# A hand-scheduled fp32 two-block transformer on one core: LayerNorm variance in columns, retention gain folded into projection rows, low pieces moved

## The chip, the cores and the metric

One core of one Trainium2 chip runs the whole program in one launch. The core has a matrix engine (TensorE, PE), three further compute engines (VectorE or DVE, ScalarE or ACT, GpSimd or POOL) and SyncE (SP), which here issues weight loads. Each engine runs its own program in order; semaphores join them. The metric is the device time of a run in microseconds, and of several runs the median.

## The reference

Two transformer blocks in fp32 over 1024 tokens of width 1024. Only the first block's mixer is touched. Cut to that:

```python
def head_group_mixer(h, positions, w_in, conv_w, conv_b, conv_ln_w, conv_ln_b, ret_gn_w, w_out):
    proj = h @ w_in
    ca, cb, rq, rk, rv, rg = jnp.split(proj, cuts, axis=-1)
    y_conv = conv_module(ca, cb, conv_w, conv_b, conv_ln_w, conv_ln_b)
    y = retention(rq, rk, rv, positions)
    mu = jnp.mean(y, axis=-1, keepdims=True)
    var = jnp.mean(jnp.square(y - mu), axis=-1, keepdims=True)
    y = (y - mu) * lax.rsqrt(var + EPS) * ret_gn_w.reshape(RET_HEADS, RET_DV)
    y_ret = jax.nn.silu(rg.astype(jnp.float32)) * y.reshape(B, S, RET_HEADS * RET_DV)
    merged = jnp.concatenate([y_conv, y_ret], axis=-1).astype(h.dtype)
    return merged @ w_out

def conv_module(a, b, conv_w, conv_b, ln_w, ln_b):
    u = a * jax.nn.sigmoid(b)
    y = ...                       # causal depthwise convolution of 31 taps, 512 channels
    mu = jnp.mean(yf, axis=-1, keepdims=True)
    var = jnp.mean(jnp.square(yf - mu), axis=-1, keepdims=True)
    yn = (yf - mu) * lax.rsqrt(var + EPS) * ln_w + ln_b
    return jax.nn.silu(yn)
```

Retention has 8 heads with keys of 32 and values of 64 columns; queries and keys get a rotary embedding. Behind the mixer come a cross attention to 256 memory rows, a squared-ReLU MLP, and a second block with windowed attention and an expert-choice feed-forward of 16 experts. These make up about seven eighths of the time, and the change leaves them alone.

## The kernel before

**Products.** Every large matrix product takes its operands split in a high and a low part (`w_hi`, `w_lo` of the weights, `act_hi`, `act_lo` of the activations) and adds three products (L469 to L471). A weight block of 512 columns and 1024 rows is loaded raw, and split in four pieces of 128x1024: ScalarE makes the high piece (`split_hi`, L456), VectorE the low one (`split_lo`, L463).

**The head.** The conv projections (T_C) come first, then query and key (T_QK), values (T_V) and gate (T_G), each over eight tiles of 128 tokens. Beside them VectorE works through the angles of the rotary embedding (`angles`, L1695 to L1707), the 31 taps of the convolution on 128x1024 (L1733), one `rope` for each query and key tile (L1761 to L1767), and the low pieces of the next weight block, all in one written order.

**The turns.** Behind T_G stand eight turns, one for each 128 tokens. In a turn TensorE makes transposes (`ret_T`, L2627), scores (`ret_scores`, L2637), key-value products for the state (L2646), and the sums (`ret_sum`, L2660 and L2664). ScalarE copies transposed queries and keys (`ret_copy`, L1147 and L1151) and squares the result (L1208). VectorE masks scores (L1827), updates the state (L1837), gates (L1819) and reduces (L1843). GpSimd decays keys and queries (L901, L928).

**The LayerNorm of the conv branch** runs beside the turns, on channels in partitions and tokens in columns, in two halves `h` of 512 tokens. ScalarE squares the centred values (L1168). VectorE adds the four channel groups of a half (`add_groups`, L1804 and L1805). TensorE multiplies by an all-ones matrix (`ln_var_sum`, L2686), so that each of 128 partitions holds the variance of 512 tokens. ScalarE takes the root of 128x512 (L1172), VectorE the reciprocal of 128x256 four times (L1864, turns 0 to 3), and GpSimd scales (`ln_scale`, L908, turns 1 to 4).

**The gain.** GpSimd multiplies each tile of the gate by `ret_gn_w` (`gate_gained`, L917), once a turn. The output projection (T_WO, blocks B_WO and B_WO + 1) reads w_out unscaled. The high pieces of its first block are made in turns 0 to 3, the low ones in turns 3, 4, 5 and 7.

Of the kernel before, what the change touches and what calls it, by code (L numbers as in the profile page):

```python
# [22 lines left out]
F32 = mybir.dt.float32  # L23
# [77 lines left out]
def build(nc, x, mem, positions, norm_mix_w, w_in, conv_w, conv_b, conv_ln_w, conv_ln_b, ret_gn_w, w_out,  # L101
# [36 lines left out]
    VT = at("vectors_T", [P, 4, 37], F32, o); o += 608  # L138
# [38 lines left out]
    VEC = at("vector_rows", [37, 512], F32, O_T + 1088)  # L177
# [4 lines left out]
    GNW = at("ret_gn_row", [P, 512], F32, o); o += 2048  # L182
    YSQ = at("ret_squares", [P, 512], F32, o); o += 2048
    SDL = at("conv_ln_rstd", [P, S], F32, o); o += 4096
    KZ = at("ret_k_decayed", [P, 2, 256], F32, o); o += 2048
# [120 lines left out]
    with ExitStack() as stack:  # L306
# [137 lines left out]
        def split_hi(b, width=512, js=range(4)):  # L444


            for j in js:
# [3 lines left out]
                if b >= 1 and j < 3:  # L451
                    nc.scalar.wait_ge(w_used, 3 * (b - 1) + j + 1 - (3 * SUMS if b >= B_I2 - 1 else 0))
                elif b >= 1:

                    nc.scalar.wait_ge(acc_ready, LAST[b - 1] + 1)
                nc.scalar.activation(WH[:, 2 * j:2 * j + 2, 0:width], raw[:, half, 2 * (j % 2):2 * (j % 2) + 2, 0:width],  # L456
                                     ACT.Copy).then_inc(w_hi, 1)

        def split_lo(b, width=512, js=range(4)):

            for j in js:
                nc.vector.wait_ge(w_hi, pieces_before(b) + j + 1)
                nc.vector.tensor_tensor(WL[:, 2 * j:2 * j + 2, 0:width],  # L463
# [10 lines left out]
        LNB = BK[5], BK[7]  # L474

# [204 lines left out]
        def residual_dve(b, n0, ni, gain_count, loaded=None, beside=None):  # L680
# [32 lines left out]
        warm, first_gain = sem("first_operand_set_then_ln_groups_added"), sem("first_gain_in")  # L713
# [10 lines left out]
        ret_gg, ret_in, ret_rs = sem("ret_gate_gained"), sem("ret_consts_in"), sem("ret_rstd")  # L724
        ln_mean, ln_d, ln_sq, ln_var, ln_sd, ln_rstd, ln_yn, ln_silu, ln_hi, ln_lo = (
            sem("ln_" + s) for s in ("mean_then_hidden_sums", "d_then_w_sums", "sq_then_ada_hi", "var_then_ada_lo", "sd", "rstd", "yn", "silu", "hi", "lo"))
# [7 lines left out]
        u_sum, w_sum, SUM0 = ln_mean, ln_d, 2  # L734
# [135 lines left out]
        def _(pool):  # L870
# [13 lines left out]
            row(SINK[:, :], sink_2[0], vec_in)  # L884
            for v in range(2):
# [7 lines left out]
            pool.wait_ge(acc_ready, T_G + 8)  # L893
            pool.dma_start(RC[:, :], rconsts[:, RX:RPERS]).then_inc(ret_in, 16)
            row(GNW[:, :], ret_gn_w, ret_in)
# [8 lines left out]
            def ln_scale(h, cs):  # L904
                pool.wait_ge(ln_rstd, 2 * h + 2)
# [10 lines left out]
            def gate_gained(t):  # L916
                pool.tensor_tensor(G[:, t, :], G[:, t, :], GNW[:, :], ALU.mult).then_inc(ret_gg, 1)  # L917

            k_decayed(0)
            k_decayed(1)  # L920
            pool.wait_ge(ret_in, 64)
            gate_gained(0)
            for t in range(NT):
                if t + 1 < NT:
# [2355 lines left out]
```

## Time and profile before

| | |
|---|---|
| three runs | 2458.54, 2469.12, 2470.46 us; median 2469.12 |
| profiled execution | 2463.76 us, of which the span is 2462.2 |
| mean granted clock of TensorE | 0.99 of full |
| TensorE busy | 2395.3 us, 97% |
| VectorE, ScalarE, GpSimd busy | 71%, 46%, 9% |
| first V product, first output-projection product | 160.17 us, 300.57 us |

Times in the profile count from the start of the span. "Busy" is the union of an engine's instructions; TensorE's weight loads (PEld) overlap its multiplications. A row of waits names the engine and operation that ended a wait, with total, count and longest. In a timeline row the numbers are start and duration, and a wait ahead of the row stands in brackets. A granted clock of 1.00 is 2.4 GHz and 0.50 is 1.2 GHz; a mean over a window lies between them.

### The profile page before, as it was taken

What the parts mean: (1) busy time and instruction counts of PE and PEld (TensorE: products, weight loads), DVE (VectorE), ACT (ScalarE), POOL (GpSimd) and SP (SyncE); (2) the same over time, 40 slices, a digit from 0 to 9 for tenths busy, and PEclk for the clock granted to TensorE, in tenths of its full rate; (3) what the DMA queues carried; (4) which work ended last, traced back from release to release, by engine and by line L of the source; (5) the groups of instructions that cost most, each with busy time, mean ns of one, the idle gap of its engine ahead of it and who ended that gap; (6) DMA issues with size and microseconds to landing.
All of it is one profiled execution on the core that took longest, in us unless ns stands there. A gap on an engine that the chain in (4) does not pass through costs nothing.

```text
span 2462.2 us, 31226 instructions
## 1 busy us (share of the span) xinstructions
PE 2395.3 (97%) x11980; PEld 1967.7 (80%) x11980; DVE 1752.0 (71%) x2188; ACT 1140.0 (46%) x1631; POOL 226.2 (9%) x232
## 2 busy tenths in 40 slices
PE   9999899999999999999999999999999999999996
PEld 7878788889888878888888898766786888888884
DVE  7999834324348986786676943577358999999987
ACT  4324624424243343333334420466154877777765
POOL 1000710000000011001100100000113211101100
PEclk9999999999999999999999999999998999999998
DMA  4111221301113224223321410100248999999996
GB/s 157 69 43 35 73 98 43 138 34 44 35 52 100 81 86 137 103 69 102 128 103 35 153 62 18 52 18 18 94 164 330 365 383 386 403 395 393 395 386 238
DMA packets 116319, 370.28 MB, mean 150 GB/s; under 512 B 6309, under 2 KB 15701, under 8 KB 116208
## 3 DMA queue, kind: packets, MB, share of 16 engines
q1 hardware_dynamic: 94832, 293.63, 31.4%
q0 software_dynamic: 21376, 75.12, 9.5%
q8 instruction: 77, 1.26, 0.2%
q14 instruction: 34, 0.28, 0.0%
HBM read 343.50 MB, written 25.26 MB: 150 GB/s over the span
## 4 chain that ended last, share of the span: by engine, by line
PE 83%; DVE 11%; issue 2%; ACT 2%; DMA 1%; POOLq 0%; SPq 0%; POOL 0%; DVEq 0%; ACTq 0%
PE banks L469 20%; PE banks L471 20%; PE banks L470 20%; DVE conv_out L1733 4%; PE banks L2859 4%; PE banks L2861 4%; PE banks L2860 4%; PE banks L3062 1%; PE banks L578 1%; PE banks L2802 1%; PE banks L2769 1%; DVE expert_w_lo L2422 1%; PE banks L3029 1%; DVE w_lo L463 1%; PE banks L2995 1%
## 5 line engine op out<-in xcount | busy, mean ns | idle before, releaser
L2422 DVE TENSOR_TENSOR expert_w_lo<-expert_w,expert_w_hi 128x2048 fp32r<-128x2048 f32 x189 | 426.9, 2287 | 28.9 <-ACT expert_w_hi L1566 27.5
L1566 ACT ACTIVATE expert_w_hi<-expert_w 128x2048 fp32r<-128x2048 f32 x192 | 366.6, 1918 | 153.2 <-PE banks L471 128.9
L469 PE MATMUL banks<-act_hi,w_hi 128*128 128x512 f32 x960 | 375.3, 391 | 0.2 <-DVE act_lo L592 0.2
L471 PE MATMUL banks<-act_hi,w_lo 128*128 128x512 f32 x960 | 373.7, 389 | 0.0
L470 PE MATMUL banks<-act_lo,w_hi 128*128 128x512 f32 x960 | 373.6, 389 | 0.0
L469 PE MATMUL banks<-w_hi,act_hi 128*128 128x512 f32 (+1 forms) x640 | 247.0, 386 | 7.5 <-DVE w_lo L463 5.3
L471 PE MATMUL banks<-w_hi,act_lo 128*128 128x512 f32 (+1 forms) x640 | 243.6, 381 | 0.0
L470 PE MATMUL banks<-w_lo,act_hi 128*128 128x512 f32 (+1 forms) x640 | 243.4, 380 | 0.0
L469 PEld LDWEIGHTS banks<-act_hi,w_hi 128*128 128x128 f32 x960 | 180.3, 188 | 38.7 <-issue 1.4
L471 PEld LDWEIGHTS banks<-act_hi,w_lo 128*128 128x128 f32 x960 | 180.2, 188 | 37.8
L470 PEld LDWEIGHTS banks<-act_lo,w_hi 128*128 128x128 f32 x960 | 180.3, 188 | 37.2
L469 PE MATMUL banks<-expert_w_hi,expert_rows_T_hi 128*128 128x512 f32 x512 | 201.8, 394 | 3.6 <-DVE expert_w_lo L2422 3.0
L471 PE MATMUL banks<-expert_w_hi,expert_rows_T_lo 128*128 128x512 f32 x512 | 200.2, 391 | 0.0
L470 PE MATMUL banks<-expert_w_lo,expert_rows_T_hi 128*128 128x512 f32 x512 | 199.9, 390 | 0.0
L456 ACT ACTIVATE w_hi<-w_raw 128x1024 fp32r<-128x1024 f32 x96 | 99.9, 1060 | 177.9 <-PE banks L471 177.8
L463 DVE TENSOR_TENSOR w_lo<-w_raw,w_hi 128x1024 fp32r<-128x1024 f32 x96 | 119.5, 1268 | 86.2 <-ACT w_hi L456 84.0
L2859 PE MATMUL banks<-w_hi,part_hi 128*128 128x512 f32 x392 | 152.5, 389 | 0.0
L2860 PE MATMUL banks<-w_lo,part_hi 128*128 128x512 f32 x392 | 152.5, 389 | 0.0
L2861 PE MATMUL banks<-w_hi,part_lo 128*128 128x512 f32 x392 | 152.5, 389 | 0.0
L1733 DVE SCALAR_TENSOR_TENSOR conv_out<-conv_in,vectors_T,conv_out 128x1024 f32<-128x1024 f32 (+1 forms) x138 | 148.6, 1140 | 3.4 <-ACT conv_out L1109 2.9
L469 PEld LDWEIGHTS banks<-w_hi,act_hi 128*128 128x128 f32 x640 | 121.2, 189 | 31.2 <-issue 5.4
L471 PEld LDWEIGHTS banks<-w_hi,act_lo 128*128 128x128 f32 x640 | 121.1, 189 | 23.2
(474 smaller groups left out, 4397.8 us busy)
## 6 DMA issues: line engine op xcount, KB each, us to landing
expert_w<-in_w_gate SPq DMA_DIRECT2D x32, 2048.0 KB, 11.5
expert_w<-in_w_up SPq DMA_DIRECT2D x32, 2048.0 KB, 11.3
expert_w<-in_w_down SPq DMA_DIRECT2D x32, 2048.0 KB, 11.0
ada_w<-in_w_ada POOLq DMA_DIRECT2D x48, 512.0 KB, 4.3
w_raw<-in_mlp_up_w SPq DMA_DIRECT2D x16, 1024.0 KB, 6.0
w_raw<-in_mlp_down_w SPq DMA_DIRECT2D x16, 1024.0 KB, 5.2
w_raw<-in_w_in SPq DMA_DIRECT2D x10, 1024.0 KB, 5.4
w_raw<-in_w_in SPq DMA_DIRECT2D x18, 512.0 KB, 6.1
```

What stands on the lines that cost most here:

```text
L456: nc.scalar.activation(WH[:, 2 * j:2 * j + 2, 0:width], raw[:, half, 2 * (j % 2):2 * (j % 2) + 2, 0:width], ACT.Copy).then_inc(w_hi, 1)
L463: nc.vector.tensor_tensor(WL[:, 2 * j:2 * j + 2, 0:width], raw[:, j // 2, 2 * (j % 2):2 * (j % 2) + 2, 0:width], WH[:, 2 * j:2 * j + 2, 0: ...
L469: nc.tensor.matmul(o_, lh, rh, start=start, stop=False)
L470: nc.tensor.matmul(o_, lh, rl, start=False, stop=False)
L471: return nc.tensor.matmul(o_, ll, rh, start=False, stop=stop)
L578: m = nc.tensor.transpose(BK[4 + q % banks][:, c * P:(c + 1) * P], (XN[:, i % 2, :] if src is None else src)[:, k * P:(k + 1) * P], IDN)
L1566: act.activation(EWH[ring][:, 2 * j:2 * j + 2, :], EW[slot][:, 2 * j:2 * j + 2, :], ACT.Copy).then_inc(w_hi, 1)
L1733: dve.scalar_tensor_tensor(out=dst, in0=src, scalar=VT[:, c, j:j + 1], in1=dst, op0=ALU.mult, op1=ALU.add).then_inc(conv_n, 1)
L2422: dve.tensor_tensor(EWL[slot][:, c, :], EW[slot][:, c, :], EWH[ring][:, c, :], ALU.subtract).then_inc(w_ready, 1)
L2859: pe.matmul(o_, h, WH[:, w, :], start=fresh and kk == 0, stop=False, skip_group_check=True)
L2860: pe.matmul(o_, h, WL[:, w, :], start=False, stop=False, skip_group_check=True)
L2861: m = pe.matmul(o_, l, WH[:, w, :], start=False, stop=kk == 1, skip_group_check=True)
```

## The change

1. `angles` works on cosine and sine together: 13 steps, ten of them on 256 columns, for 24 of 128.
2. `rope` makes two products of 512 columns and two sums, for four products of 256 and two sums.
3. `ret_gn_w` becomes the 38th of the vectors that are loaded as rows and transposed to columns. The splits of the retention half of w_out multiply by it: ScalarE makes two 512-column copies with a scale for one of 1024, VectorE two scalar-tensor-tensor steps for one subtraction. `gate_gained`, its row and its semaphore go.
4. The variance is made as a column of tokens: `ln_var_sum` takes the squares as stationary operand and one column of ones as the moving one, 16 products a half. ScalarE takes one root, VectorE one reciprocal, of 128x8. `ln_rstd_row` spreads a column back into rows of 512 by four products with the identity (after the sums of turns 2 and 3), ScalarE copies each row (`ln_row`, turns 3 and 4), and GpSimd scales in turns 3 to 6.
5. The order is rewritten: high pieces of B_WO before the turns and in turns 0 to 2, low pieces in turns 0 to 2 and 7, the first query copy ahead of the squares; the state starts as a copy.

```diff
+                if b in (B_WO, B_WO + 1) and half == 1:
+                    for k in (2 * j, 2 * j + 1):
+                        i_ = nc.scalar.activation(WH[:, k, 0:width], raw[:, half, k % 4, 0:width], ACT.Copy, scale=VT[:, k - 4, 37:38])
...
+                if b in (B_WO, B_WO + 1) and j >= 2:
+                    for k in (2 * j, 2 * j + 1):
+                        i_ = nc.vector.scalar_tensor_tensor(out=WL[:, k, 0:width], in0=raw[:, 1, k % 4, 0:width], scalar=VT[:, k - 4, 37:38],
+                                                            in1=WH[:, k, 0:width], op0=ALU.mult, op1=ALU.subtract)
...
-                    gate_gained(t + 1)
                 if t + 2 < NT - 1:
                     k_decayed(t + 2)
-                if 1 <= t < 5:
-                    ln_scale((t - 1) // 2, (2 * ((t - 1) % 2), 2 * ((t - 1) % 2) + 1))
+                if 3 <= t < 7:
+                    ln_scale((t - 3) // 2, (2 * ((t - 3) % 2), 2 * ((t - 3) % 2) + 1))
...
+                if t in (3, 4):
+                    ln_row(t - 3)
+                if t < 3:
+                    split_hi(B_WO, js=(t + 1,))
...
-                dve.tensor_tensor(tmp[0], ps[:, :, 0, :], co, ALU.mult)
-                dve.tensor_tensor(tmp[1], ps[:, :, 1, :], si, ALU.mult)
-                dve.tensor_tensor(tmp[2], ps[:, :, 0, :], si, ALU.mult)
-                dlink(dve.tensor_tensor(tmp[3], ps[:, :, 1, :], co, ALU.mult))
+                for n, product in enumerate((by_cos, by_sin)):
+                    i_ = dve.tensor_tensor(product, pairs, CS1[:, n, t, :].unsqueeze(1).to_broadcast([P, 32, 16]), ALU.mult)
...
             def ln_var_sum(h):
-                pe.wait_ge(ln_sum, LN0 + h + 3)
-                pe.matmul(LNB[h][:, :], ONESM, SQ[:, 0, h * 512:(h + 1) * 512], start=True, stop=True).then_inc(ln_var, 1)
+                pe.wait_ge(ln_sq, h + 1)
+                for w in range(4 * h, 4 * h + 4):
+                    for c in range(4):
+                        m = pe.matmul(VCB[:, w:w + 1], SQ[:, c, tok(w)], ONESM[:, 0:1], start=(c == 0), stop=(c == 3), skip_group_check=True)
+                m.then_inc(ln_var, 1)
+
+            def ln_rstd_row(h):
+                pe.wait_ge(ln_sum, LN0 + 3)
+                for w in range(4):
+                    m = pe.matmul(RSB[h][:, w * P:(w + 1) * P], SDC[:, 4 * h + w:4 * h + w + 1].to_broadcast([P, P]), IDN,
+                                  start=True, stop=True, skip_group_check=True)
+                m.then_inc(ln_mean, 1)
...
-            ln_var_sum(0)
             pe.wait_ge(acc_act, freed(T_G + 6)[1])
             ret_scores(0)
             ret_T(1)
-            ln_var_sum(1)
+            pe.wait_ge(acc_act, freed(T_G + 7)[1])
+            ln_var_sum(0)
             for t in range(NT):
...
                 ret_sum(t)
+                if t == 0:
+                    ln_var_sum(1)
+                if t in (2, 3):
+                    ln_rstd_row(t - 2)
```

TensorE's order from the last gate product into turn 1, in the kernel before (the row of 128x512 with `conv_squares` is the variance sum of a half):

```order
L2686 MATMUL banks<-conv_squares,consts_sb 128x512
L2637 MATMUL banks<-ret_q_pairs,ret_qk_T 128x256 x4
L2627 MATMUL banks<-consts_sb,ret_qk 128x128 x4
L2686 MATMUL banks<-conv_squares,consts_sb 128x512
L2627 MATMUL banks<-consts_sb,ret_qk 128x128 x4
L2637 MATMUL banks<-ret_q_pairs,ret_qk_T 128x256 x4
L2646 MATMUL banks<-ret_v,ret_k_decayed 32x64 x8
L2664 MATMUL banks<-ret_v,ret_scores 128x64 x8
```

The same place in the changed kernel:

```order
L2650 MATMUL banks<-ret_q_pairs,ret_qk_T 128x256 x4
L2640 MATMUL banks<-consts_sb,ret_qk 128x128 x4
L2701 MATMUL banks<-consts_sb,conv_squares 128x1 x16
L2640 MATMUL banks<-consts_sb,ret_qk 128x128 x4
L2650 MATMUL banks<-ret_q_pairs,ret_qk_T 128x256 x4
L2659 MATMUL banks<-ret_v,ret_k_decayed 32x64 x8
L2677 MATMUL banks<-ret_v,ret_scores 128x64 x8
L2701 MATMUL banks<-consts_sb,conv_squares 128x1 x16
```

The first variance sum moved behind the first scores and the second transposes, the second one behind the sums of turn 0, and each is 16 products now.

VectorE's order in turns 0 to 2 of the kernel before, from the masks of turn 1:

```order
L1827 TENSOR_TENSOR ret_scores<-banks,ret_mask 128x2x256 x2
L1864 RECIPROCAL conv_ln_rstd<-conv_ln_rstd 128x256
L1837 SCALAR_TENSOR_TENSOR ret_state<-ret_state,ret_columns,banks 128x256 x2
L1819 TENSOR_TENSOR ret_gate<-banks,ret_gate 128x512
L1843 TENSOR_REDUCE ret_stats<-ret_squares 128x8
L1827 TENSOR_TENSOR ret_scores<-banks,ret_mask 128x2x256 x2
L1864 RECIPROCAL conv_ln_rstd<-conv_ln_rstd 128x256
L1837 SCALAR_TENSOR_TENSOR ret_state<-ret_state,ret_columns,banks 128x256 x2
```

In the changed kernel, from the masks of turns 0 and 1:

```order
L1841 TENSOR_TENSOR ret_scores<-banks,ret_mask 128x2x256 x4
L474 TENSOR_TENSOR w_lo<-w_raw,w_hi 128x1024
L1851 COPY ret_state<-banks 128x512
L1833 TENSOR_TENSOR ret_gate<-banks,ret_gate 128x512
L1860 TENSOR_REDUCE ret_stats<-ret_squares 128x8
L1841 TENSOR_TENSOR ret_scores<-banks,ret_mask 128x2x256 x2
L474 TENSOR_TENSOR w_lo<-w_raw,w_hi 128x1024
L1854 SCALAR_TENSOR_TENSOR ret_state<-ret_state,ret_columns,banks 128x256 x2
L1833 TENSOR_TENSOR ret_gate<-banks,ret_gate 128x512
L1860 TENSOR_REDUCE ret_stats<-ret_squares 128x8
L1841 TENSOR_TENSOR ret_scores<-banks,ret_mask 128x2x256 x2
L1881 RECIPROCAL conv_ln_rstd_col<-conv_ln_rstd_col 128x8
```

Between masks and state, where a 128x256 reciprocal stood in each turn, a low piece of w_out stands now, and one reciprocal of 128x8 is left in turn 2.

## Rows read from the trace of the kernel before

**Rows 1.** page, section 1, and one group of section 5 (busy us, mean ns)

```profile
PE 2395.3 (97%) x11980; PEld 1967.7 (80%) x11980; DVE 1752.0 (71%) x2188; ACT 1140.0 (46%) x1631; POOL 226.2 (9%) x232
...
L456 ACT ACTIVATE w_hi<-w_raw 128x1024 fp32r<-128x1024 f32 x96 | 99.9, 1060 | 177.9 <-PE banks L471 177.8
```

**Rows 2.** waits of TensorE, 0 to 330 us (total us, times, longest)

```profile
PE banks L469 <- DVE w_lo L463: 5.0, 2, 4.8
...
PE banks L2646 <- DVE ret_state L1837: 3.5, 2, 3.2
...
PE banks L2637 <- ACT ret_q_pairs L1151: 1.0, 2, 0.8
...
PE banks L2686 <- DVE conv_squares L1805: 0.8, 1, 0.8
...
PE banks L2627 <- ACT ret_q_pairs L1151: 0.6, 1, 0.6
```

**Rows 3.** timeline, VectorE, first 159 us (start, duration)

```profile
41.08 0.23 DVE L1695 TENSOR_SCALAR rope_tmp<-angle 128x128 f32<-128x128 f32 x1
...
114.65 0.68 DVE L1716 TENSOR_TENSOR conv_in<-banks,conv_out 128x512 f32<-128x512 f32 x1
...
126.02 0.42 DVE L1761 TENSOR_TENSOR rope_tmp<-banks,cos_sin 128x256 f32<-128x256 f32 x1
...
158.81 4.62 DVE L463 TENSOR_TENSOR w_lo<-w_raw,w_hi 128x1024 fp32r<-128x1024 f32 x4
```

**Rows 4.** timeline, TensorE, ends of two projections

```profile
111.46 0.39 PE L471 MATMUL banks<-act_hi,w_lo 128*128 128x512 f32 x1
...
160.17 0.77 PE L469 MATMUL banks<-w_hi,act_hi 128*128 128x512 f32 x1 [4.80 <-DVE w_lo L463]
```

**Rows 5.** timeline, TensorE, one turn, and key-value products

```profile
266.43 0.61 PE L2627 MATMUL banks<-consts_sb,ret_qk 128*128 128x128 f32 x4
...
269.44 1.89 PE L2664 MATMUL banks<-ret_v,ret_scores 128*128 128x64 f32 x16
...
271.17 0.61 PE L2627 MATMUL banks<-consts_sb,ret_qk 128*128 128x128 f32 x4
...
290.33 0.43 PE L2646 MATMUL banks<-ret_v,ret_k_decayed 128*32 128x64 f32 x16 [0.24 <-DVE ret_state L1837]
```

**Rows 6.** timeline, VectorE, in the turns

```profile
270.26 1.74 DVE L1864 RECIPROCAL conv_ln_rstd<-conv_ln_rstd 128x256 f32<-128x256 f32 x1
...
275.00 4.87 DVE L463 TENSOR_TENSOR w_lo<-w_raw,w_hi 128x1024 fp32r<-128x1024 f32 x1
...
292.77 2.62 DVE L1868 TENSOR_TENSOR conv_lo<-conv_squares,conv_hi 128x2048 fp32r<-128x2048 f32 x1 [0.20 <-ACT conv_hi L1182]
```

**Rows 7.** timeline, GpSimd, in the turns

```profile
277.53 1.27 POOL L917 TENSOR_TENSOR ret_gate<-ret_gate,ret_gn_row 128x512 f32<-128x512 f32 x1
```

**Rows 8.** timeline, TensorE, the old sum and the router

```profile
256.23 1.02 PE L2686 MATMUL banks<-conv_squares,consts_sb 128*128 128x512 f32 x2
...
1795.50 1.86 PE L3081 MATMUL banks<-router_w,router_in_T 128*128 128x16 f32 x16
...
1836.25 4.12 PE L3081 MATMUL banks<-router_w,router_in_T 128*128 128x16 f32 x32
```

**Rows 9.** timeline, ScalarE, the last turns

```profile
287.61 0.58 ACT L1147 ACTIVATE ret_qk_T<-banks 128x512 f32<-128x512 f32 x1
```

**Rows 10.** windows (busy PE, PEld, DVE, ACT, POOL; PEclk, DMA share, GB/s)

```profile
254.00:294.00 40.00, 34.97 (x348) 28.60 (x349) 38.24 (x51) 25.82 (x44) 34.86 (x34) 1.00 0.11 37
...
296.00:298.00 2.00, 1.73 (x5) 1.38 (x6) 2.00 (x4) 0.56 (x2) 0.29 (x1) 0.60 0.00 0
...
298.00:301.00 3.00, 3.00 (x19) 2.96 (x18) 1.70 (x3) 0.20 (x1) 0.00 (x0) 0.70 0.38 89
...
340.00:400.00 60.00, 60.00 (x294) 50.22 (x293) 34.70 (x46) 25.84 (x44) 0.00 (x0) 1.00 0.14 46
...
1838.00:1841.00 3.00, 3.00 (x21) 3.00 (x22) 2.42 (x9) 1.83 (x4) 0.61 (x2) 0.71 0.97 302
```

More of the change, by code:

```diff
@@ L474, in build @@
         LNB = BK[5], BK[7]
+        RSB = BK[5], BK[3]
+        VCB = BK[3]
         def back_bank(t):
@@ L892, in _ @@
             pool.wait_ge(ret_in, 32)
-            pool.wait_ge(acc_ready, T_G + 8)
+            pool.wait_ge(acc_ready, T_G + 6)
             pool.dma_start(RC[:, :], rconsts[:, RX:RPERS]).then_inc(ret_in, 16)
-            row(GNW[:, :], ret_gn_w, ret_in)
             def k_decayed(t):
@@ L1190, in _ @@
                 gate_silu(t)
+            act.wait_ge(ret_in, 32)
+            ret_copy(0)
             ln_square(0)
@@ new lines, in angles @@
+                a = ANK[:, :, :, :].rearrange("p n t f -> p n (t f)")
+                kk = RT[:, 0:2, 0:128]
+                angle = ANG[:, :, :].rearrange("p t f -> p (t f)")
+                both = angle.unsqueeze(1).to_broadcast([P, 2, 128])
+                dve.tensor_scalar(kk[:, 0, :], angle, float(1 / TWO_PI), 0.25, ALU.mult, ALU.add)
+                dlink(dve.tensor_scalar(kk[:, 1, :], angle, float(1 / TWO_PI), 0.0, ALU.mult, ALU.add))
+                dlink(dve.tensor_scalar(kk, kk, MAGIC, None, ALU.add))
@@ new lines, in angles @@
+                dlink(dve.tensor_scalar(kk, kk, MAGIC, None, ALU.subtract))
+                dlink(dve.scalar_tensor_tensor(out=a, in0=kk, scalar=-c1, in1=both, op0=ALU.mult, op1=ALU.add))
+                dlink(dve.scalar_tensor_tensor(out=a, in0=kk, scalar=-c2, in1=a, op0=ALU.mult, op1=ALU.add))
+                dlink(dve.scalar_tensor_tensor(out=a, in0=kk, scalar=-c3, in1=a, op0=ALU.mult, op1=ALU.add))
+                dlink(dve.tensor_scalar(a[:, 0, :], a[:, 0, :], float(np.pi / 2), None, ALU.add))
@@ L1708, in angles @@
+                dlink(dve.tensor_scalar(kk, a, float(1 / TWO_PI), MAGIC, ALU.mult, ALU.add))
+                dlink(dve.tensor_scalar(kk, kk, MAGIC, None, ALU.subtract))
+                dlink(dve.scalar_tensor_tensor(out=a, in0=kk, scalar=-TWO_PI, in1=a, op0=ALU.mult, op1=ALU.add))
+                dlink(dve.tensor_scalar(a, a, 3.1415925, None, ALU.min))
+                dlink(dve.tensor_scalar(a, a, -3.1415925, None, ALU.max))
                 dve.tensor_copy(POSF[:, 0:1], POS[:, 0:1]).then_inc(trig, 1)
@@ L1835, in ret_state_new @@
                 dve.wait_ge(ret_state, t + 1)
+                if t == 0:
+                    dve.tensor_copy(STATE[:, :, :], KVB[:, :].rearrange("p (g n) -> p g n", g=2)).then_inc(ret_state, 1)
+                    return
                 for g in range(2):
@@ L1860, in ln_center, with ln_recip @@
                                   ALU.subtract).then_inc(ln_d, 1)
-            def ln_recip(q):
-                dve.wait_ge(ln_sd, q // 2 + 1)
-                dve.reciprocal(SDL[:, q * 256:(q + 1) * 256], SDL[:, q * 256:(q + 1) * 256]).then_inc(ln_rstd, 1)
+            def ln_recip():
+                dve.wait_ge(ln_sd, 1)
+                dve.reciprocal(SDC[:, :], SDC[:, :]).then_inc(ln_sum, 1)
             def ln_low(h):
@@ L1871, in _ @@
             ln_center(1)
-            for h in range(2):
-                dve.wait_ge(ln_sq, h + 1)
-                add_groups(SQ, h)
             ret_mask(0)
-            ln_recip(0)
             for t in range(NT):
```

101 lines of the change are left out of this document (44 added, 57 removed).

## The prediction

> **What bounds the kernel now.** I read the page first: TensorE is busy 97% of the span, VectorE 71%, ScalarE 46%, GpSimd 9% [rows 1]. So an edit pays only by time that TensorE does not wait, or work that TensorE no longer does; a half-idle engine made faster gives nothing by itself. Next I read TensorE's waits up to 330 us, the stretch that holds every place the diff touches [rows 2]. Two are large: 4.8 us at the first product of the V projection, for a low piece of weights, and 3.2 us inside the turns, for the retention state. Three are small (1.0, 0.8 and 0.6 us, the 1.0 in two waits), and come from the first query copies and the old variance sums. Everything that can be won by ending waits is in this list.
>
> **The head: angles and ropes.** The 4.8 us end with VectorE's four-piece split, which starts at 158.81 because VectorE reaches it late, behind conv taps and ropes [rows 3]. VectorE runs without a gap from the angles to there, so what it saves earlier moves that start. The angles lose 11 of 24 linked steps. A 128-column step takes 0.23 [rows 3], so about 2 us go, the steps on 256 columns being somewhat longer. But little of this reaches 158.81: VectorE passes the block-2 split on the way, and that split's last piece needs a buffer that the last conv product (111.46 + 0.39) frees [rows 4]. From there one ScalarE piece of 1.06 [rows 1] and one VectorE piece of 4.62/4 = 1.16 [rows 3] follow: 114.1, with the hand-overs 114.2, where VectorE went on at 114.65 before. So the angles give 0.45 of their 2.
>
> A rope was four products of 256 columns and two sums; now it is two products of 512 and two sums. A 256-column one takes 0.42, a 512-column one 0.68 [rows 3]: 2 x 0.68 against 4 x 0.42 is 0.32 less. Successive VectorE rows overlap by some 0.08, and net of that the gain is about 0.12. I take 0.12 (bounds 0.12 and 0.32), seven times before 158.81: 0.85. Together **-1.3**: the first V product moves from 160.17 [rows 4] to about 158.9, and the two projections behind it, which TensorE leads, carry that on to the turns.
>
> **The turns: what is taken away.** One turn of TensorE is 4.74 us from transpose to transpose, without a hole [rows 5], and VectorE fills the same time. The 3.2 us come from VectorE: a split that takes 1.16 elsewhere took 4.87 at 275.00, and it ended 1.0 after GpSimd's gate product of 277.53 + 1.27 [rows 6, 7]. The state update behind it was late, and TensorE's state product waited. The change moves that split to turn 0, two others to turns 1 and 2, deletes the four 1.74 us reciprocals [rows 6] whose places they take, and deletes the gate products from GpSimd. Thus a VectorE turn loses 1.74 and gains 1.16 (or a scaled pair, whose nearest row is 2 x 0.68), and GpSimd's rate scaling begins only in turn 3. I count the waits of 3.2, 1.0, 0.8 and 0.6 as gone except 0.3 of the 1.0, which is seen in a late turn: **-5.3**. The two old sums go too: two pairs last 1.02 [rows 8], 0.85 without the tail that overlaps what follows: **-1.7**.
>
> **The turns: what is added.** Each half's variance is now 16 products with a 128x128 stationary operand and one moving column. A plain fp32 product shows as two load-and-multiply pairs (the retention sums, 8 products, are x16), so that is 32 pairs, twice. No row has one moving column. From above: the router's 16 moving columns take 1.86 for 16 pairs [rows 8], 0.116 each; 128 columns by 64 take 1.89/16 = 0.118 [rows 5]. From below: a 32-column stationary operand, 0.43/16 = 0.027 [rows 5]. I take 0.11, since the 16- and the 64-column rows agree, which says that the load and not the moving width sets it, and the new pairs load 128 columns like them: 64 x 0.11 = **+7.0** (bounds 1.7 and 7.5). The Trainium skill, "TensorE: Matmul & The Clock Gate", section "Back-to-back issue gap", gives a floor of about 25 ns between matmuls of 1 to 64 columns; the router's 0.116 does not reach that floor, and by it the term would be 1.6 us.
>
> The two row broadcasts are 8 pairs each with 128 columns: 16 x 0.11 = **+1.8**. ScalarE copies a row of 512 in turns 3 and 4, at 0.58 [rows 9]; the second sits ahead of a query copy that TensorE needs, about **+0.5** (bounds 0 and 0.6). The square root and the reciprocal now work on eight columns; they lie in turns 1 and 2 on engines with room, and their readers come a turn later: 0. The scaled splits of block 6 and its two extra ScalarE instructions lie under 60.00 busy of 60 us of TensorE [rows 10]: 0; without that cover they would cost some 0.3 a piece. The extra row of gains is a small early load, needed by nobody until the vectors are transposed: 0. Turns: -5.3 - 1.7 + 7.0 + 1.8 + 0.5 = **+2.3**.
>
> **The clock.** Over 254 to 294 us TensorE has its full clock though it idles 5 of 40 us, the 3.2 us hole included [rows 10]. At the turns' end it falls to 0.60 for 2 us and 0.70 for 3: 2 x 0.4 + 3 x 0.3 = 1.7 lost [rows 10]. And it falls without any idle in the router: 1838 to 1841, busy 3.00 of 3.00 with 16-column pairs, clock 0.71 [rows 10], 32 such pairs taking 4.12 where 16 took 1.86 [rows 8]. The new bursts are 32 pairs with narrower moving operands still. I take one such fall for each burst, at 1.7: **+3.3**. The fall at the turns' end exists today and stays.
>
> **Sum.** 2463.76 (the profiled execution; its span is 2462.2) - 1.3 + 2.3 + 3.3 = **2468**. The profiled execution lies 5.4 below the median of the runs, 2469.12, which spread over 12 us; so 0.5% (12.3 us) is about what can be told from no change.
>
> **Rivals.**
> (a) The clock holds through the bursts, as it held through the 3.2 us hole: 2463.8 - 1.3 + 2.3 = 2464.8. The first V product takes 0.77 against 0.39 [rows 4], a fall after 4.8 us of idle; should the shorter hole of 3.5 avoid that too, another 1.6 go, and it is 2463. For it speaks the 1.00 of the turns; against it the router.
> (b) Pairs with one moving column cost what the 32-column ones do: 64 x 0.027 = 1.7 instead of 7.0, and no time for a fall: 2459.5. Against it stands that the router gained nothing from its narrow operand.
> (c) VectorE is held again, now in turn 6, where its low piece of 2048 columns runs beside GpSimd's rate scaling and gate scaling, which now stand back to back. The hold of 275.00 cost 4.87 - 1.16 = 3.7; with the last query's wait up to 5. Against it: the same low piece took 2.62 at 292.77 beside GpSimd [rows 6]. About 2472. The Trainium skill, "SBUF — State Buffer", section "🔬 SBUF: two separate sides", has VectorE and GpSimd share a port pair that one holds for a whole instruction; by it the hold would be one GpSimd instruction, 1.27, and the row of 275.00 shows three times that.
> (d) The other side: the clock falls in the first burst and does not return before the wide products of the output projection, some 40 us later, since the second burst and the turns' small products follow. Each us at half clock costs 0.5: +20, so 2463.8 + 1.0 + 20 = 2485. It is slower by over 0.5% from some 23 us at half clock. Against it: the turns hold 1.00 today with these products.
>
> **Chances.** Forecast 0.40, (a) 0.28, (b) 0.12, (c) 0.08, (d) 0.07, and 0.05 for what I do not see. The likeliest case alone spans 2463 to 2473. The range of **2456 to 2480** takes in (a), (b) and (c) and half of the spread of runs, and leaves (d) out. Slower: most of (d), some of (c) and of the unseen, 0.11. Faster: it needs 2451.5, eight below (b), so only a part of (b) and the unseen, 0.07. Same: 0.82.
>
> **What the changed profile should show.** The first V product near 158.9. Two runs of 32 pairs with one moving column, some 3.5 us each at full clock and longer at a low one; a clock below 1.00 beside each. No state wait of 3 us; low pieces in turns 0 to 2 near 1.16. The output projection's first product 4.3 us later than now. Wrong would make it: bursts under 1 us (b), clock 1.00 throughout (a), a low piece above 4 us in turn 6 (c), or turns of 8 us (d).

## The result and the profile after

Eight runs of each kernel gave a median of 2475.91 us (2470.03 to 2478.24) after and 2468.72 (2458.54 to 2471.33) before. The ratio on record is 1.0045, with a 95% interval of 1.003 to 1.0059; the two medians alone give 1.0029. The change made the kernel slower, by 0.3 to 0.45%. The forecast was 2468 and no difference to be told. Its range held the time by its width, not by its terms, and its direction was not that of the result.

The profiled execution of the changed kernel took 2470.03 us, its fastest of the eight; the span is 2468.4, 6.2 above that of before. Its mean granted clock was 0.986 of full, that of the other seven 0.984 to 0.987, against 0.99 in the profiled execution of before. From its page:

```profile
PE 2406.4 (97%) x12056; PEld 1981.0 (80%) x12056; DVE 1738.4 (70%) x2156; ACT 1142.0 (46%) x1636; POOL 213.8 (9%) x224
```

Against [rows 1], TensorE has 11 us more of busy time, so what was lost is work or a slower clock at least as much as waiting. TensorE's waits up to 340 us, to be read against [rows 2]:

```profile
PE banks L2673 <- issue: 4.6, 1, 4.6
...
PE banks L480 <- DVE w_lo L474: 4.1, 2, 3.9
...
PE banks L2650 <- ACT ret_q_pairs L1160: 0.8, 1, 0.8
```

The state wait of 3.2 us and the variance sums' waits are gone. A wait of 4.6 us stands in front of the cross product of the last turn (L2673). Its releaser isn't named; VectorE's rows below show it. In the kernel before, the same wait was 1.84:

```profile
296.27 1.91 PE L2660 MATMUL banks<-ret_state,ret_q_decayed 128*128 128x256 f32 x4 [1.84 <-issue]
```

The first V product starts at 159.26 (160.17 before [rows 4]). TensorE in time order, from the first burst to the output projection (L2701 is a variance burst, L2640 the transposes that open a turn, L2707 a row broadcast, L480 at 309.16 the first output-projection product):

```profile
252.49 3.63 PE L2701 MATMUL banks<-consts_sb,conv_squares 128*128 128x1 f32 x32
...
259.81 5.67 PE L2701 MATMUL banks<-consts_sb,conv_squares 128*128 128x1 f32 x32
265.34 1.09 PE L2640 MATMUL banks<-consts_sb,ret_qk 128*128 128x128 f32 x4
...
272.85 0.61 PE L2640 MATMUL banks<-consts_sb,ret_qk 128*128 128x128 f32 x4
...
277.51 1.11 PE L2707 MATMUL banks<-consts_sb,conv_ln_rstd_col 128*128 128x128 f32 x8
278.46 0.60 PE L2640 MATMUL banks<-consts_sb,ret_qk 128*128 128x128 f32 x4
...
304.05 2.05 PE L2673 MATMUL banks<-ret_state,ret_q_decayed 128*128 128x256 f32 x4 [4.58 <-issue]
...
309.16 0.77 PE L480 MATMUL banks<-w_hi,conv_hi 128*128 128x512 f32 x1
```

The first burst takes 3.63 us, as the forecast has it, and the second, with the same 32 pairs, 5.67. The transposes behind it take 1.09 where a full clock gives 0.61: the clock has fallen inside the second burst. The windows show it (busy PE, PEld, DVE, ACT, POOL; granted clock, DMA share, GB/s):

```profile
256.00:260.00 4.00, 4.00 (x48) 3.36 (x48) 2.27 (x3) 1.44 (x3) 1.30 (x2) 1.00 0.00 0
260.00:264.00 4.00, 4.00 (x26) 4.00 (x26) 2.33 (x4) 1.54 (x2) 0.00 (x0) 0.65 0.00 0
264.00:268.00 4.00, 4.00 (x19) 3.22 (x19) 0.00 (x0) 0.60 (x1) 0.00 (x0) 0.50 0.00 0
268.00:272.00 4.00, 4.00 (x33) 3.10 (x29) 2.42 (x3) 2.39 (x4) 0.61 (x1) 0.57 0.02 6
272.00:276.00 4.00, 4.00 (x45) 3.26 (x43) 2.90 (x6) 2.95 (x6) 1.34 (x2) 1.00 0.73 260
...
300.00:304.00 4.00, 0.00 (x0) 0.00 (x0) 4.00 (x4) 1.59 (x3) 1.01 (x2) 0.77 0.00 0
304.00:308.00 4.00, 3.95 (x15) 3.63 (x15) 3.66 (x6) 0.00 (x0) 0.00 (x0) 0.50 0.12 11
308.00:312.00 4.00, 4.00 (x14) 3.42 (x14) 1.28 (x2) 2.54 (x4) 2.29 (x5) 0.50 0.90 294
```

TensorE is busy 4.00 of 4.00 us from 256 on, and yet has 0.65, 0.50 and 0.57 of its clock. There is a second low stretch behind the hole, from 300 to 312. Before, the turns' end cost 5 us at 0.60 and 0.70 [rows 10]. Who made the hole is seen on VectorE and on GpSimd at the end of turn 6:

```profile
298.11 5.05 DVE L1885 TENSOR_TENSOR conv_lo<-conv_squares,conv_hi 128x2048 fp32r<-128x2048 f32 x1 [0.86 <-ACT conv_hi L1195]
303.09 0.86 DVE L1854 SCALAR_TENSOR_TENSOR ret_state<-ret_state,ret_columns,banks 128x256 f32<-128x256 f32 x2
```

```profile
296.48 2.53 POOL L921 TENSOR_TENSOR conv_out<-conv_out,conv_ln_rstd 128x512 f32<-128x512 f32 x2
298.95 2.06 POOL L927 TENSOR_TENSOR ret_gate<-ret_gate,ret_stats 128x512 f32<-128x512 f32 x2
```

VectorE's low piece starts at 298.11 and takes 5.05 where the same piece took 2.62 before [rows 6]. It ends 2.15 after GpSimd's scaling ended (298.95 + 2.06), and the state that TensorE needs stands behind it, at 303.09. So it looks like the hold of 275.00 [rows 6, 7] at another place: a VectorE piece that stands still until the GpSimd instructions beside it are done. In the kernel before it was GpSimd that stood still here; its gate scaling took 4.09 for two:

```profile
292.20 4.09 POOL L914 TENSOR_TENSOR ret_gate<-ret_gate,ret_stats 128x512 f32<-128x512 f32 x2
```

A good place to compare kernels is the first score product of the cross attention, some 220 us after the turns. Of the change only scaled splits of w_out lie between, and TensorE is busy 168.5 of the 170 us from 330 to 500 in both kernels. In every profile the difference to the kernel before that stands at 316 us still stands at 772, within 0.1 us. The product, before and after:

```profile
523.71 1.89 PE L2769 MATMUL banks<-x_k_T,x_q_T 128*128 128x256 f32 x8
```

```profile
533.78 1.89 PE L2796 MATMUL banks<-x_k_T,x_q_T 128*128 128x256 f32 x8
```

So 10.1 us were lost in the stretch that was changed. The 6.2 of the span are less: 1.75 are won back between 1572 and 1788 us, where the clock of this profile is 1.00 over 1600 to 1780 and that of before 0.99, and 1.9 later. No edit lies there, and the clock of such stretches differs from one execution to the next. In the table, times of that product:

| kernel | first score product, us | against the first profile of before |
|---|---|---|
| before, first and second profile | 523.71, 524.94 | 0, +1.2 |
| changed | 533.78 | +10.1 |
| e1, 64 moving columns | 529.54 | +5.8 |
| e2, short bursts | 521.95 | -1.8 |
| e3, GpSimd waits | 532.39 | +8.7 |
| e4, state first | 533.23 | +9.5 |
| e5, gain alone on before | 520.20 | -3.5 |
| e6, new end of turn 6 | 532.50 | +8.8 |
| e7, short bursts and new end | 518.29 | -5.4 |
| e8, 64 columns and new end | 522.88 | -0.8 |
| e9, parts 1 to 3 on before | 518.72 | -5.0 |

### The profile page after: what moved, and what is told of

Its sections match the earlier page's. It is cut to its first block, busy times and chain, and to the rows that moved or that the text cites. A ratio compares the mean times of both kernels' runs of the same rounds, so it can differ in the third digit from the quotient of the medians.

```text
span 2468.4 us, 31341 instructions
## 1 busy us (share of the span) xinstructions
PE 2406.4 (97%) x12056; PEld 1981.0 (80%) x12056; DVE 1738.4 (70%) x2156; ACT 1142.0 (46%) x1636; POOL 213.8 (9%) x224
## 4 chain that ended last, share of the span: by engine, by line
PE 85%; DVE 10%; ACT 2%; issue 2%; DMA 1%; POOLq 0%; SPq 0%; POOL 0%; DVEq 0%; ACTq 0%
PE banks L480 20%; PE banks L482 20%; PE banks L481 20%; PE banks L2886 4%; PE banks L2888 4%; PE banks L2887 4%; DVE conv_out L1751 4%; PE banks L3089 1%; PE banks L591 1%; PE banks L2829 1%; PE banks L2796 1%; DVE expert_w_lo L2435 1%; PE banks L3056 1%; DVE w_lo L474 1%; PE banks L3022 1%
## 5 line engine op out<-in xcount | busy, mean ns | idle before, releaser
L480 PE MATMUL banks<-act_hi,w_hi 128*128 128x512 f32 x960 | 375.3, 391 | 0.2 <-DVE act_lo L605 0.2
L480 PE MATMUL banks<-w_hi,act_hi 128*128 128x512 f32 (+1 forms) x640 | 246.1, 385 | 6.7 <-DVE w_lo L474 4.4
L480 PEld LDWEIGHTS banks<-act_hi,w_hi 128*128 128x128 f32 x960 | 180.2, 188 | 38.8 <-issue 1.4
L480 PE MATMUL banks<-expert_w_hi,expert_rows_T_hi 128*128 128x512 f32 x512 | 202.1, 395 | 2.5 <-DVE expert_w_lo L2435 1.9
L474 DVE TENSOR_TENSOR w_lo<-w_raw,w_hi 128x1024 fp32r<-128x1024 f32 x92 | 110.7, 1227 | 87.1 <-ACT w_hi L461 85.1
L480 PEld LDWEIGHTS banks<-w_hi,act_hi 128*128 128x128 f32 x640 | 120.8, 189 | 30.3 <-issue 4.5
```

What stands on the lines that cost most here:

```text
L474: nc.vector.tensor_tensor(WL[:, 2 * j:2 * j + 2, 0:width], raw[:, j // 2, 2 * (j % 2):2 * (j % 2) + 2, 0:width], WH[:, 2 * j:2 * j + 2, 0: ...
L480: nc.tensor.matmul(o_, lh, rh, start=start, stop=False)
```

## The experiments

The theory after the result: two things lost the time. The clock falls in the bursts, because their moving operand is one column; and at the end of turn 6 the low piece is held by GpSimd, which makes a hole and a second low stretch. Rivals: the falls come from many short pairs with 128-column loads, whatever they move; and the hole comes from a late high piece.

**e1: 64 moving columns.** The sums are written 64 times over, and one is read.

```diff
-                        m = pe.matmul(VCB[:, w:w + 1], SQ[:, c, tok(w)], ONESM[:, 0:1], ...
+                        m = pe.matmul(VCB[:, 64 * w:64 * w + 64], SQ[:, c, tok(w)], ONESM[:, 0:64], ...
```

> The changed kernel with the variance products moving 64 equal columns of ones instead of one (64 columns of each sum are written, one is read). Theory A: the clock falls in the second burst because its moving operand is one column wide; then pairs still cost 0.11 (3.5 to 3.8 us a burst), the clock stays at 1.00 through 250 to 290 us, and the output projection begins some 5 us earlier than the 309.2 of the changed kernel, near 304. Rival B: it falls because 64 weight loads of 128 columns with short products follow each other within a few us, whatever the products' width; then the second burst takes 5 to 6 us again and the projection begins near 309.

Measured: ratio 1.0019 (1.0006 to 1.0032) to the kernel before, all ten runs within 2465.9 to 2468.2 us. TensorE's two bursts, and the window that holds the second:

```profile
252.39 3.68 PE L2701 MATMUL banks<-consts_sb,conv_squares 128*128 128x64 f32 x32
...
259.70 3.74 PE L2701 MATMUL banks<-consts_sb,conv_squares 128*128 128x64 f32 x32
```

```profile
260.00:264.00 4.00, 4.00 (x37) 3.83 (x38) 2.22 (x4) 1.53 (x3) 0.00 (x0) 1.00 0.00 0
```

The loads are the same, a pair costs 0.115 to 0.117 (0.113 in the changed kernel's first burst), and the clock stays at 1.00; the projection's first product is at 304.27. That decides for the narrow operand against the rival, in this place: 32 pairs with one column let the clock fall, 32 with 64 columns don't, at the same price. The hole of 4.6 us is there as in the changed kernel.

**e2: short bursts.** VectorE adds the four channel groups of the squares, as before, ahead of and behind the first masks; then 4 products a half suffice.

```diff
             ln_center(1)
+            dve.wait_ge(ln_sq, 1)
+            add_groups(SQ, 0)
             ret_mask(0)
+            dve.wait_ge(ln_sq, 2)
+            add_groups(SQ, 1)
...
-                    for c in range(4):
-                        m = pe.matmul(VCB[:, w:w + 1], SQ[:, c, tok(w)], ONESM[:, 0:1], start=(c == 0), stop=(c == 3), ...
+                    m = pe.matmul(VCB[:, w:w + 1], SQ[:, 0, tok(w)], ONESM[:, 0:1], start=True, stop=True, ...
```

> The changed kernel with the four channel groups of the squares added on VectorE first (two adds for each half, as the kernel before did), so that each half's variance needs 4 products instead of 16. If the bursts are what was lost: 8 pairs in about 1.0 us each, 5.3 us less on TensorE, no fall of the clock between 256 and 272 (another 5), so the output projection begins near 299 instead of 309.2, and the time falls by 7 to 10 us. Rival: the additions on VectorE (4 us ahead of turn 0) delay the first masks and TensorE waits for them; then only 5 us or less are won.

Measured: ratio 1.0004 (0.9993 to 1.0015). The first output-projection product is at 297.55, 11.6 us earlier than in the changed kernel. TensorE:

```profile
252.76 0.95 PE L2704 MATMUL banks<-consts_sb,conv_squares 128*128 128x1 f32 x8
254.34 0.66 PE L2644 MATMUL banks<-consts_sb,ret_qk 128*128 128x128 f32 x4 [0.63 <-ACT ret_q_pairs L1160]
...
258.19 1.00 PE L2704 MATMUL banks<-consts_sb,conv_squares 128*128 128x1 f32 x8
...
292.92 1.56 PE L2677 MATMUL banks<-ret_state,ret_q_decayed 128*128 128x256 f32 x4 [2.57 <-issue]
```

Each burst takes 1.0 with its tail, and the one new wait among them is 0.63 us for a query copy. So 16 products for each half were the dear part of the change, by their own time (48 pairs fewer at 0.11 are 5.3 us) and by the clock (4.8, worked out below). The hole at the end is 2.57 here, 2.0 shorter, and the low clock behind it is still there. The edit doesn't touch that end. What differs is which engine stands still there, VectorE's low piece or GpSimd's gate scaling, which now takes 4.08 for two instead of 2.06:

```profile
289.00 3.04 DVE L1885 TENSOR_TENSOR conv_lo<-conv_squares,conv_hi 128x2048 fp32r<-128x2048 f32 x1 [0.86 <-ACT conv_hi L1195]
```

```profile
289.86 4.08 POOL L927 TENSOR_TENSOR ret_gate<-ret_gate,ret_stats 128x512 f32<-128x512 f32 x2
```

So 2.0 of the 11.6 us are not shown to be won by the short bursts.

**e3: GpSimd waits for the low piece** before it scales gate tiles 2 and 3.

```diff
                 if t in (5, 6):
+                    if t == 6:
+                        pool.wait_ge(ln_lo, 1)
                     ret_scale(2 * t - 10)
```

> The changed kernel with GpSimd's gate scaling of tiles 2 and 3 waiting until VectorE's low piece of turn 6 is done. Hold theory: that low piece took 5.05 us because GpSimd's scaling ran beside it to 301.0; without it, it takes 2.2 to 2.7, TensorE's wait ahead of the last sum falls from 4.6 to about 2.1, and the projection begins 2.5 to 4 us earlier. Rival: the low piece is late because its high piece on ScalarE is late (ready 298.1), and is slow by itself; then it takes about 5 again and the wait stays above 4.

Measured: one execution, 2471.46 us. VectorE's low piece, and GpSimd's rate scaling (its gate scaling now follows at 304.13):

```profile
301.00 3.04 DVE L1887 TENSOR_TENSOR conv_lo<-conv_squares,conv_hi 128x2048 fp32r<-128x2048 f32 x1 [0.86 <-ACT conv_hi L1197]
```

```profile
299.39 2.50 POOL L921 TENSOR_TENSOR conv_out<-conv_out,conv_ln_rstd 128x512 f32<-128x512 f32 x2
```

The piece takes 3.04 and the hole is 2.57 instead of 4.58. It still ends 2.15 after the last GpSimd instruction beside it (299.39 + 2.50), so it isn't slow by the lateness of the high piece alone. But this one execution doesn't show what the edit is worth: e2, without it, has the same 3.04 and 2.57. And the projection's first product is at 309.23, not earlier. The first scores stood 1.35 us later already (a clock of 0.83 instead of 0.91 over 150 to 170 us), and here the clock fell at the end of the first burst too (the transposes behind it took 1.09 us), which cost another 1.55.

**e4: state first.** Two lines of VectorE change places.

```diff
-                    elif t == 6:
-                        ln_low(0)
                     ret_state_new(t)
+                    if t == 6:
+                        ln_low(0)
```

> The changed kernel with VectorE's last state update ahead of the low piece of turn 6 instead of behind it. Theory: the 4.6 us wait ahead of the last sum is for this state, so it falls below 0.7; the low piece is then still held or not, and TensorE may wait for it (0 to 3 us) ahead of the projection, which begins near 304 to 306 with a shorter low clock; 3 to 6 us less than the changed kernel. Rival: the same wait reappears whole ahead of the projection (above 4 us), and the time is unchanged within 1 us.

Measured: ratio 1.0056 (1.0034 to 1.0077), no better than the changed kernel. TensorE's waits:

```profile
PE banks L480 <- DVE act_lo L1868: 3.9, 1, 3.9
...
PE banks L2673 <- issue: 0.2, 1, 0.2
```

The state's wait is 0.2, but the projection now waits 3.9 for the activations' low parts, which stand behind the low piece, the gate and a weight piece in VectorE's order. The rival is right: the wait has moved behind the last sum. The low piece took 3.68 and ended, once more, 2.15 after GpSimd's scaling beside it.

**e5: the gain alone**, on the kernel before: part 3 of the change and nothing else.

```diff
-                    gate_gained(t + 1)
...
-            row(GNW[:, :], ret_gn_w, ret_in)
...
+            pool.dma_start(VEC[37:38, :], ret_gn_w.rearrange("(a n) -> a n", a=1)).then_inc(vec_in, 16)
...
+                if b in (B_WO, B_WO + 1) and j >= 2:
```

> The kernel before with part 3 of the change alone: the retention gain in the rows of w_out, GpSimd's eight gate products gone, all else (the old variance, the low pieces in turns 3 to 5 and 7) as before. Theory: the 3.2 us wait for the state in turn 4 came from VectorE's low piece standing beside GpSimd's work; with the gate products gone GpSimd's chain is 1.3 us shorter in each turn, so the low piece there takes 1.2 to 2.5 instead of 4.9 and the wait is below 1; the output projection begins 2 to 4 us earlier than in the kernel before. Rival: the low piece is then held by the rate scaling (2.5 us for two) instead, and 1 to 3 us of the wait stay.

Measured: ratio 0.9974 (0.9961 to 0.9986): faster. VectorE's low piece in its turn 3, behind which stands the state that TensorE needs in turn 4, and TensorE's waits for the state:

```profile
275.65 1.30 DVE L474 TENSOR_TENSOR w_lo<-w_raw,w_hi 128x1024 fp32r<-128x1024 f32 x1
```

```profile
PE banks L2665 <- issue: 1.2, 1, 1.2
PE banks L2651 <- DVE ret_state L1842: 1.2, 1, 1.2
```

The piece takes 1.30 instead of 4.87, and turn 4 has no wait; a wait of 1.2 stands in turn 6 instead, so theory and rival both have a part. That the gain's edit ended the hold of 4.87 isn't shown: e10 has none either, without the edit. The wait ahead of the last sum is 1.2 where it was 1.84, and there the clock now stays at 1.00, up to 308 us.

**e6: another end of turn 6**, after e3 and e4.

```diff
+                if t == 6:
+                    pool.wait_ge(ln_lo, 1)
                 if 3 <= t < 7:
                     ln_scale((t - 3) // 2, (2 * ((t - 3) % 2), 2 * ((t - 3) % 2) + 1))
...
+            def low_part(cs, last):
+                i_ = dve.tensor_tensor(half(CL, 0)[:, cs], half(SQ, 0)[:, cs], half(CH, 0)[:, cs], ALU.subtract)
+                if last:
+                    i_.then_inc(ln_lo, 1)
...
-                        ln_low(0)
+                        dve.wait_ge(ln_hi, 1)
+                        low_part(slice(0, 2), False)
                     ret_state_new(t)
+                    if t == 6:
+                        low_part(slice(2, 4), True)
+                        ret_c(0)
+                        ret_c(1)
                 else:
                     split_lo(B_WO, js=(3,))
-                    ret_c(0)
-                    ret_c(1)
```

> The changed kernel with another order at the end of turn 6: VectorE does half of the low piece, then the state, then the other half and the first two activation low parts, and only then gate, reduction and weight low piece; GpSimd begins its last rate and gate scaling when that low piece is done. Variance bursts unchanged. Theory: neither the state nor the activations are late, the 4.6 us hole ahead of the last sum is below 0.7, no other wait takes its place, the clock holds there, and from 330 us on everything stands 5 to 7 us earlier than in the changed kernel (about 10 us behind the kernel before becomes 3 to 5). Rival, after the run with the state first: a wait of 2 us or more appears ahead of the projection again.

Measured: ratio 1.0007 (0.9993 to 1.002), against 1.0045 of the change. The waits at the end are 0.8 and 1.0 instead of 4.6, and the clock there is 1.00. At the first score product only 1.3 us of it are seen. The profiled execution has a longer low stretch in the bursts:

```profile
256.00:260.00 4.00, 4.00 (x33) 2.85 (x32) 0.27 (x1) 0.87 (x2) 0.00 (x0) 0.51 0.00 0
...
264.00:268.00 4.00, 4.00 (x20) 4.00 (x20) 1.85 (x3) 1.46 (x2) 0.00 (x0) 0.50 0.00 0
...
272.00:276.00 4.00, 4.00 (x29) 2.66 (x26) 2.39 (x3) 2.55 (x5) 0.61 (x1) 0.50 0.02 4
304.00:308.00 4.00, 3.24 (x27) 2.93 (x25) 4.00 (x7) 2.72 (x5) 1.54 (x2) 1.00 0.01 2
```

From 256 to 276 us TensorE was busy all the time at half its clock, twice as long as in the changed kernel's profile. The position of one execution could not settle this run; e8 does.

**e7: short bursts and the new end.** The edits of e2 and e6 together.

> The same order at the end of turn 6, with the variance bursts of 8 pairs (channel groups added on VectorE first). Theory: the two repairs add up. The run with the short bursts stood 1.8 us ahead of the kernel before at 330 us; without its 2.6 us hole and the low clock that follows it, 5 to 8 us ahead; the ratio to the kernel before is 0.997 to 0.999. Rival: with TensorE early, VectorE's added work in turns 0 to 2 or ScalarE's copies become the next wait, and the gain over the short bursts alone is below 2 us.

Measured: ratio 0.9967 (0.9954 to 0.998), median 2458.60 us, nine runs within 2457.4 to 2460.7. The two repairs add up, though the end is worth 3.7 us here (521.95 - 518.29), since the hole of e2 was the shorter one. TensorE's remaining waits in the turns:

```profile
PE banks L2704 <- DVE act_lo L1870: 1.0, 1, 1.0
PE banks L2664 <- ACT ret_q_pairs L1162: 0.8, 1, 0.8
PE banks L2687 <- issue: 0.8, 1, 0.8
PE banks L2654 <- ACT ret_q_pairs L1162: 0.6, 1, 0.6
```

It beats both kernels: the changed one by some 17 us, the one before by less, since that one's median was 2467.36 in this comparison and 2461.01, 2460.95 and 2468.72 in the others.

**e8: 64 columns and the new end.** The edits of e1 and e6 together.

> The changed kernel with both 64 moving columns in the variance products and the other order at the end of turn 6. It prices the end alone, with the clock of the bursts held: against the run with 64 columns, which stood 5.8 us behind the kernel before at 330 us. Theory: the hole ahead of the last sum was 4.6 us and the low clock behind it cost 2 to 3 us more, against some 1.8 us of short waits in the new order, so at 330 us it stands 0.5 us ahead to 1.5 us behind the kernel before, and the low clock of 20 us in the run with the new end alone was the bursts', not the end's: here the clock is 1.00 from 250 to 300 us. Rival: the new end itself lets the clock fall; then it is below 1.00 somewhere in 250 to 300 again and at least 3 us stay.

Measured: ratio 1.0 (0.9988 to 1.0011). The windows of the second burst and of the end:

```profile
260.00:264.00 4.00, 4.00 (x38) 4.00 (x38) 2.68 (x4) 1.54 (x2) 0.00 (x0) 1.00 0.00 0
296.00:300.00 4.00, 4.00 (x27) 3.63 (x27) 4.00 (x7) 1.86 (x5) 3.13 (x3) 1.00 0.01 2
```

The clock is 1.00 in all of 250 to 308 us. The end alone is worth 529.54 - 522.88 = 6.7 us: 2.8 of waits (4.6 against 0.8 and 1.0), the rest what the low clock behind the old hole cost. That the low stretch of e6 was the bursts' is shown by this pair, with one profile of each.

**e9: parts 1 to 3 on the kernel before.** To the edit of e5 come the angles and the ropes of the change, whose core is:

```diff
-                dlink(dve.tensor_tensor(tmp[3], ps[:, :, 1, :], co, ALU.mult))
+                for n, product in enumerate((by_cos, by_sin)):
+                    i_ = dve.tensor_tensor(product, pairs, CS1[:, n, t, :].unsqueeze(1).to_broadcast([P, 32, 16]), ALU.mult)
```

> The kernel before with parts 1 to 3 of the change (angles, ropes, gain folded), and the old variance and order. Theory: the parts are additive, so 0.9 us at the head on top of the run with the gain alone (3.5 us ahead of the kernel before at 330 us): 4 to 5 us ahead there, ratio to the kernel before 0.996 to 0.998. Rival: an earlier head meets later squares on VectorE, and TensorE waits 0.5 us or more longer at the variance sums; then no more than 3.5 us.

Measured: ratio 0.9984 (0.9972 to 0.9996), median 2458.27; 5.0 us ahead at the first score product, 1.5 more than e5. The kernel before ran at 2460.95 in this comparison and at 2467.36 in that of e5 and e7, so the three ratios are not to be ranked; the medians of e5, e7 and e9 are within 1.4 us of each other.

**e10: the kernel before once more**, with no edit.

> The kernel before, unchanged, profiled once more, since its runs spread over 14 us where the runs of other orders spread over 3 to 4. Theory: the spread is the clock's; this execution differs from the first profile (2463.8 us) only where the granted clock is low, by half of the difference in low time: at the V projection (about 160 us), at the turns' end (about 297) and about the router (1840 to 1890). Rival: the waits of the turns themselves differ (the 3.2 us for the state is absent or longer), so that the spread is the hold's.

Measured: 2465.07 us. VectorE's low piece of turn 4, and TensorE's wait for the state:

```profile
275.71 1.73 DVE L463 TENSOR_TENSOR w_lo<-w_raw,w_hi 128x1024 fp32r<-128x1024 f32 x1
```

```profile
PE banks L2646 <- DVE ret_state L1837: 0.8, 1, 0.8
```

The 4.87 and the 3.2 of the first profile are not there: the piece takes 1.73, turn 4 has no wait, and the 0.8 stands in turn 6. This time it was GpSimd that stood still, 3.50 for two rate scalings that took 2.50 in the first profile:

```profile
275.07 3.50 POOL L908 TENSOR_TENSOR conv_out<-conv_out,conv_ln_rstd 128x512 f32<-128x512 f32 x2
```

Against that, the clock was low for longer at the V projection (0.83 over 150 to 170 us, 0.91 in the first profile) and at the turns' end, behind a wait as long as in the first profile:

```profile
294.37 2.04 PE L2660 MATMUL banks<-ret_state,ret_q_decayed 128*128 128x256 f32 x4 [1.83 <-issue]
```

```profile
300.00:304.00 4.00, 4.00 (x11) 3.07 (x10) 1.64 (x3) 3.97 (x6) 2.82 (x6) 0.50 0.92 321
```

Over 250 to 300 us it is 0.94 on average, against 0.97. So the hold does come and go, as the rival has it, but the spread is not shown to be the hold's: the execution without it is the longer one, by 1.3 us, and what it lost lies where its clock is low, as the theory has it.

This also moves the reading of e5. Against this second profile e5 is 4.7 us ahead at the first score product, and 4.3 of them come behind the last cross product, where its clock is 1.00 (e7 and e9 have 1.00 there too, with waits of 0.8 and 1.2 in front). So what the gain alone wins lies at least in part at the turns' end, and not in turn 4.

## Why the prediction was wrong

By its own sum it came to +4.3 against the profiled execution; at the first score product the changed kernel stands at +10.1. The sum had the right sign. It was called no difference because three runs of before spread over 12 us and 0.5% was taken for the least that can be told; eight runs of each told the 0.3 to 0.45% of the result.

**The head** (-1.3) measured -0.9. The ropes are right: VectorE goes from 126.02 to 128.14 before and from 126.00 to 127.99 after, 0.13 each. The angles gave nothing, not 0.45: they end 2.3 us earlier, and at 114.63 VectorE stands where it stood (114.65 [rows 3]). It had waited for TensorE on the way. The cap was seen, but set too high. The clock of the V projection falls behind the shorter wait too (its first product takes 0.77 after 3.92 us as after 4.80), so the 1.6 of rival (a) don't come.

**The turns without the clock.** The pair price of 0.11 holds: 3.63 us for the first burst, 0.113 a pair, and 0.115 with 64 moving columns; rival (b) is out. The Trainium skill ("TensorE: Matmul & The Clock Gate", section "Back-to-back issue gap") has a floor of about 25 ns for 1 to 64 moving columns, and for a stream of loads and products a spacing set by both. These pairs with 128-column loads stay far above the floor, and the near equal 0.113 and 0.115 agree with the load setting their price. A row broadcast lengthens a turn by 0.9, two by 1.8, as said. The last query copy's wait rose by 0.5, as said.

**The clock of the bursts** (+3.3) is the first mis-sized term. The mechanism was right: here the clock fell with TensorE fully busy, and e1 shows that in this place it was the width. But it was sized from the turns' end, where wide products follow. In the profile only the second burst's clock fell, and the small products behind it ran at half rate until 272: 2.0 us inside the burst, and 7.51 us instead of 4.77 from its transposes to the next, together 4.8. In e6 the low stretch was 20 us, and the slower runs of the changed kernel have a lower mean clock than the profiled one (0.984 in three of the four slowest), so the usual loss may be larger. The forecast lay between rivals (a) and (d), nearer to (a) than the runs do.

**"The fall at the turns' end exists today and stays"** is the step that failed. The wait there grew from 1.84 to 4.58, because the low piece of turn 6 is held by GpSimd's scaling; that is rival (c), which had 0.08. The list that was to hold "everything that can be won by ending waits" left these 1.84 out, so nothing was asked of them. Of the growth 2.0 are the hold's outcome: with the same end, e1 has a piece of 5.08 and a wait of 4.60, and e2 3.04 and 2.57. The stretch from the last cross product to the first score product, with a low clock at its start, lengthened by another 2.3 us. Together 5.0, nearly the whole gap of 5.8 between +4.3 and +10.1; the 1.5 of the bursts' clock and the 0.4 of the head come on top, and some 1.1 less, which no row here places, was lost elsewhere in the turns. That the longer hole made the 2.3 isn't shown: in e10 the same stretch of the kernel before is 3.1 longer than in its first profile, behind the same wait.

The 2.62 of the same piece in the kernel before was read as evidence against a hold, though GpSimd's scaling beside it took 4.09 for two there and 2.06 after: the one or the other engine is held, and which of them it is differs. The Trainium skill ("SBUF — State Buffer", section "🔬 SBUF: two separate sides") has the one that starts first hold a port pair for the whole instruction. The runs agree that one engine stands and the other goes. How long it stands differs: at 5.05, and at 3.68 in e4, VectorE stood until GpSimd's whole back-to-back chain was done; at 1.73 in e10 and 3.04 in e2 it went ahead between two GpSimd instructions, and GpSimd stood.

**The waits taken away** (-5.3) were taken from one execution. The 3.2 us for the state were there (the turn that held it shrank by 3.3), but in e10 the kernel before does without them. A gain read from one profile was counted whole. How often the hold comes is open. Nor does the spread of before's runs tell, for it goes with the clock: of its 68 runs beside the experiments, the 20 with a mean granted clock of 0.990 or 0.991 took 2457.6 to 2461.0 us, the 19 with 0.986 or 0.987 took 2466.6 to 2471.6. The first profile, 2463.76 at 0.99, is longer than all of those 20, which would fit a hold that comes seldom, but this is only argued.

What stays open is when the clock falls in a burst: from the first on through the second (e6), in each of them with a recovery between (e3, e4), or only in the second (the changed kernel).

## What to carry to other kernels

A matrix product with one moving column isn't free when its stationary operand has 128: here it cost 0.11 us a pair, and behind bursts of it TensorE ran at half its clock; reduce on an engine with room first, or move more columns for the same price. When a step is moved later on one engine, look for what it now stands beside on the engine that can hold it up (GpSimd for VectorE here), and for everything queued behind it: three orders of the same VectorE steps moved a wait of 4 us from the state to the activations and then, with GpSimd waiting too, down to 0.8 and 1.0. A hold that one profile shows is worth a second profile before it is counted as a gain.

## What was not expected of the hardware

That the granted clock differed with the width of the moving operand while TensorE was busy without a gap: 32 pairs with one column, 5.67 us and a clock of 0.50 (1.2 GHz) behind them; 32 pairs with 64 columns, 3.74 us and 1.00 (2.4 GHz). And that with the same instructions in the same order now VectorE and now GpSimd was held: 4.87 and 1.73 us for one low piece in two executions of one kernel, 2.50 and 3.50 for the two GpSimd instructions beside it.
